# Expert weights loaded in halves, with a fourth down buffer, in a two-layer encoder trunk

## The diff under test

Each gate-up buffer becomes two halves by k (half j holds k tiles 4j to 4j+3 of both experts). Each half has its own load, its own semaphore, its own wait on TensorE and its own release. A source row of 32 KB per partition in one transfer becomes two pieces of 8 KB in each of two transfers. There are four down buffers instead of three; the new one lies where `slot_w` and `slot_v` and the first `YK` buffer lay, and the two slot arrays move. Ahead of the last h store stands the down load of pair 2 instead of pair 1's gate-up; pair 1's first half is issued after the store, its second half after the first gather has landed, and then the down load of pair 3. In the loop, the down weights run two pairs ahead of the gate-up weights up to pair 9, and behind the gate-up weights of their own pair from pair 10. All engines but SyncE read the flag ahead of the pairs. Some semaphores are merged.

```diff
+        gu_half = [[units(a + 8 * j, 8).rearrange("p (h x) -> p h x", h=2) for j in range(2)] for a in (18, 42)]
-        dn = [units(a, 8).rearrange("p (h f n) -> p h f n", h=2, f=FE // P) for a in (34, 58, 8)]
+        dn = [units(a, 8).rearrange("p (h f n) -> p h f n", h=2, f=FE // P) for a in (34, 58, 91, 8)]
...
+            def gate_up_load(L, e, j):
+                src = w_gu[L, e, :, :].rearrange("p (h j x) -> p j h x", h=2, j=2)
+                sp.dma_start(gu_half[e % 2][j], src[:, j, :, :]).then_inc(w_gs[e % 2][j], 16)
...
                     if t == NT - 1:
                         sp.wait_ge(p_o, 16 * L + 8)
-                        sp.dma_start(gu[1], w_gu[L, 1, :, :]).then_inc(w_gs[1], 16)
+                        sp.dma_start(dn[2], w_dn[L, 2, :, :]).then_inc(w_ds[2], 16)
                     sp.wait_ge(s_h, NT * (2 * L + 1) + t + 1)
                     sp.dma_start(h_dram[L][t * P:(t + 1) * P, :], HTOK[1][:, t, :]).then_inc(r_hd, 16)
-
+                gate_up_load(L, 1, 0)
+                sp.wait_ge(e_xg[0], 16 * (4 * L + 1))
+                gate_up_load(L, 1, 1)
                 sp.wait_ge(r_lg, 4 * (L + 1))
-                sp.dma_start(dn[2], w_dn[L, 2, :, :]).then_inc(w_ds[2], 16)
+                sp.dma_start(dn[3], w_dn[L, 3, :, :]).then_inc(w_ds[3], 16)
                 sp.dma_start(GAIN[2 * L + 2], gains[2 * L + 2, :, :]).then_inc(ld_gain, 16)
                 for e in range(2, NPAIR):
-                    sp.wait_ge(e_GU, B + e - 1)
-                    sp.dma_start(gu[e % 2], w_gu[L, e, :, :]).then_inc(w_gs[e % 2], 16)
-                    if e > 2:
-                        sp.dma_start(dn[e % 3], w_dn[L, e, :, :]).then_inc(w_ds[e % 3], 16)
+                    for j in range(2):
+                        sp.wait_ge(e_GU, 2 * (B + e - 2) + j + 1)
+                        gate_up_load(L, e, j)
+                    d = e + 2 if e < 8 else e
+                    if d not in (8, 9) or e < 8:
+                        sp.wait_ge(e_D, B + d - 3)
+                        sp.dma_start(dn[d % 4], w_dn[L, d, :, :]).then_inc(w_ds[d % 4], 16)
...
-                sp.dma_start(gu[0], w_gu[L, 0, :, :]).then_inc(w_gs[0], 16)
+                for j in range(2):
+                    gate_up_load(L, 0, j)
...
-            def gate_up_products(out, xT, w):
-                for k in range(KT):
+            def gate_up_products(out, xT, w, j):
+                for n in range(KT // 2):
+                    k = j * (KT // 2) + n
...
                 pe.wait_ge(r_fl, L + 1)
+                more = nc.tensor.value_load(flag[0:1, 0:1], min_val=0, max_val=TOK)
...
-                    pe.wait_ge(w_gs[e % 2], 16 * (8 * L + e // 2 + 1))
...
-                    gate_up_products(pb[2 + e % 2], xgT[e % 2], gu[e % 2]).then_inc(e_GU, 1)
+                    for j in range(2):
+                        pe.wait_ge(w_gs[e % 2][j], 16 * (8 * L + e // 2 + 1))
+                        gate_up_products(pb[2 + e % 2], xgT[e % 2], gu[e % 2], j).then_inc(e_GU, 1)
...
-                more = nc.tensor.value_load(flag[0:1, 0:1], min_val=0, max_val=TOK)
                 with pe.If(more > CAP):
```

More of the change, by code:

```diff
@@ L171, in trunk_program @@
         q_scale = pc[:, 993:1001]
-        gu = [units(a, 16).rearrange("p (h k n) -> p h k n", h=2, k=KT) for a in (18, 42)]
-        dn = [units(a, 8).rearrange("p (h f n) -> p h f n", h=2, f=FE // P) for a in (34, 58, 8)]
-        DN_USES = [len(range(s, NPAIR, 3)) for s in range(3)]
+        gu_half = [[units(a + 8 * j, 8).rearrange("p (h x) -> p h x", h=2) for j in range(2)] for a in (18, 42)]
+        gu = [units(a, 16).rearrange("p (j h k n) -> p j h k n", j=2, h=2, k=KT // 2) for a in (18, 42)]
+        dn = [units(a, 8).rearrange("p (h f n) -> p h f n", h=2, f=FE // P) for a in (34, 58, 91, 8)]
         mc = units(18, 11)
@@ L261, in trunk_program @@
         YK = [units(a, 8).rearrange("p (t d) -> p t d", t=NT) for a in (91, 66)]
-        slot_w = units(91).rearrange("p (t h c) -> p t h c", t=NT, h=2)
-        slot_v = units(92).rearrange("p (t h c) -> p t h c", t=NT, h=2)
+        slot_w = units(74).rearrange("p (t h c) -> p t h c", t=NT, h=2)
+        slot_v = units(75).rearrange("p (t h c) -> p t h c", t=NT, h=2)
         slot_wT = units(99).rearrange("p (t c) -> p t c", t=NT)
@@ L310, in trunk_program @@
         pb = [ctx.enter_context(nc.psum_tensor(f"bank{i}", [P, U], f32)) for i in range(8)]
-        ld_c, ld_p, ld_ab, ld_w4, ld_dist = (sem(n) for n in
-            ("constants_loaded", "params_loaded", "wab_loaded", "w4_loaded", "dist_loaded"))
+        ld_c, ld_p, ld_w4 = (sem(n) for n in ("constants_loaded", "params_loaded", "w4_then_wab_then_dist_loaded"))
         ld_gain = sem("gain_loaded")
@@ L317, in trunk_program @@
         ld_wo = sem("w_out_loaded")
-        ld_rt = sem("router_loaded")
+        ld_rt = sem("router_loaded_then_y_stored")
         s_ss, s_rstd = sem("sumsq_done"), sem("rstd_done")
@@ L355, in trunk_program @@
         r_hd = sem("h_stored")
-        w_gs, w_ds = sems("gate_up_loaded", 2), sems("down_loaded", 3)
+        w_gs = [sems(f"gate_up_loaded{s}_half", 2) for s in range(2)]
+        w_ds = sems("down_loaded", 4)
         e_xg = sems("expert_gathered", 4)
@@ L370, in trunk_program @@
             "attn_out", "attn_copied"))
-        st_y = sem("y_stored")
         X_DONE = [0, 8, 24, 32, 48]
@@ L395, in _ @@
             sp.wait_ge(f_ps, F_SPEC + 10)
-            sp.dma_start(wab, w_ab[:, :, :]).then_inc(ld_ab, 16)
+            sp.dma_start(wab, w_ab[:, :, :]).then_inc(ld_w4, 16)
             sp.wait_ge(c_oc, 8)
@@ L428, in moe_loads @@
                     sp.wait_ge(e_D, NPAIR * (L + 1) - 1)
-                    sp.dma_start(gu[0], w_gu[L, 0, :, :]).then_inc(o["w"], 16)
+                    for j in range(2):
+                        src = w_gu[L, 0, :, :].rearrange("p (h j x) -> p j h x", h=2, j=2)
+                        sp.dma_start(gu_half[0][j], src[:, j, :, :]).then_inc(o["w"], 16)
                     sp.dma_start(dn[2], w_dn[L, 0, :, :]).then_inc(o["w"], 16)
@@ L433, in moe_loads @@
                         with sp.Fori(lo, NPAIR) as e:
-                            g_src = w_gu[L, bass.ds(e, 1), :, :].rearrange("o p n -> (o p) n")
+                            g_src = w_gu[L, bass.ds(e, 1), :, :].rearrange("o p (h j x) -> (o p) j h x", h=2, j=2)
                             d_src = w_dn[L, bass.ds(e, 1), :, :].rearrange("o p n -> (o p) n")
                             sp.wait_ge(o["pe"], e * 4 + 4 * (r - 1) * NPAIR)
-                            sp.dma_start(gu[0], g_src).then_inc(o["w"], 16)
+                            for j in range(2):
+                                sp.dma_start(gu_half[0][j], g_src[:, j, :, :]).then_inc(o["w"], 16)
                             sp.dma_start(dn[2], d_src).then_inc(o["w"], 16)
@@ L451, in moe_loads @@
                         if s == 1:
-                            sp.wait_ge(e_GU, NPAIR)
+                            sp.wait_ge(e_GU, 2 * NPAIR)
                         sp.dma_start(aw[s], w_qkv[s, :, :, :]).then_inc(ld_wc[s], 16)
             def first_loads(L):
-                sp.dma_start(gu[0], w_gu[L, 0, :, :]).then_inc(w_gs[0], 16)
+                for j in range(2):
+                    gate_up_load(L, 0, j)
                 for s in range(2):
@@ L466, in _ @@
             sp.wait_ge(e_D, NPAIR)
-            sp.dma_start(dist, dconst[:, :].rearrange("p (b k) -> p b k", b=2)).then_inc(ld_dist, 16)
+            sp.dma_start(dist, dconst[:, :].rearrange("p (b k) -> p b k", b=2)).then_inc(ld_w4, 16)
             sp.wait_ge(a_pm, 14)
@@ L475, in _ @@
                 sp.wait_ge(s_h, 4 * NT + t + 1)
-                sp.dma_start(y_out[t * P:(t + 1) * P, :], HTOK[4][:, t, :]).then_inc(st_y, 16)
-            sp.wait_ge(st_y, 16 * NT)
+                sp.dma_start(y_out[t * P:(t + 1) * P, :], HTOK[4][:, t, :]).then_inc(ld_rt, 16)
+            sp.wait_ge(ld_rt, 64 + 16 * NT)
         @block.tensor
@@ L555, in _ @@
                     filter_spectra(2 * (m - 5))
-            pe.wait_ge(ld_ab, 16)
+            pe.wait_ge(ld_w4, 32)
             for t in range(NT):
@@ L875, in _ @@
             out_proj(0, lambda k: OA[:, k, :] if k < 4 else OB[:, k - 4, :])
-            def gate_up_products(out, xT, w):
-                for k in range(KT):
+            def gate_up_products(out, xT, w, j):
+                for n in range(KT // 2):
+                    k = j * (KT // 2) + n
                     for h in range(2):
                         cols = slice(CAP * h, CAP * h + CAP)
-                        i = mm(out[cols, :], xT[:, k, cols], w[:, h, k, :], start=(k == 0), stop=(k == KT - 1))
+                        i = mm(out[cols, :], xT[:, k, cols], w[:, j, h, n, :], start=(k == 0), stop=(k == KT - 1))
                 return i
@@ L931, in down @@
                         pe.wait_ge(e_yd, B + e)
-                    pe.wait_ge(w_ds[e % 3], 16 * (DN_USES[e % 3] * L + e // 3 + 1))
```

(19 more changed lines are left out.)

## The computation

```python
def hier_moe(h, w_group, w_expert, w_gate, w_up, w_down):
    ...  # top-1 of 4 groups, top-2 of its 8 experts -> comb (token, group, expert)
    out = jnp.zeros_like(t)
    for g in range(N_GROUPS):
        hg = jax.nn.silu(jnp.einsum('td,edf->tef', t, w_gate[g])) * jnp.einsum('td,edf->tef', t, w_up[g])
        out = out + jnp.einsum('tef,efd->td', hg * comb[:, g, :, None], w_down[g])
    return out.reshape(B, L, Dm)
```

## Baseline

| | before |
|---|---|
| median of 3 | 1356.1 us (1349.8 to 1358.27) |
| profiled execution's own time, span | 1356.38 us, 1354.5 us |
| TensorE busy | 1157.7 us, 85% |
| granted TensorE clock, mean | 0.93 |
| DMA, mean over the span | 201 GB/s |
| chain that ended last: TensorE, DMA | 65%, 23% |
| of it, gate-up weights | 21% |

### One profiled run, no edit

One profiled execution on the slowest core, in us unless ns is written; L12 is line 12 of the kernel. 1 busy time (PEld: TensorE's weight loads), 2 busy tenths in 40 slices (PEclk: granted clock), 3 DMA queues, 4 the chain that ended last, 5 costly groups with the idle time before them and its releaser, 6 DMA issues.

```text
span 1354.5 us, 14700 instructions
## 1 busy us (share of the span) xinstructions
PE 1157.7 (85%) x6034; PEld 579.9 (43%) x6034; DVE 383.4 (28%) x869; ACT 270.6 (20%) x617; POOL 224.4 (17%) x250
## 2 busy tenths in 40 slices
PE   5999999998689879599778876999999598778884
PEld 3444444666579735333222223446445433222221
DVE  2511220243556423511011116003823411111116
ACT  3111211305343221111111112003711111111111
POOL 1000000242854000111111002002610211111002
PEclk9999999799799989799898998999999699999987
DMA  9211200000000350669999987004400679999974
GB/s 365 82 62 44 83 0 0 0 0 0 2 3 3 146 248 31 257 266 423 425 430 429 432 362 319 0 0 201 192 1 31 263 290 429 430 429 430 428 329 186
DMA packets 26685, 272.68 MB, mean 201 GB/s; under 512 B 7072, under 2 KB 7600, under 8 KB 16688
## 3 DMA queue, kind: packets, MB, share of 16 engines
q1 hardware_dynamic: 17392, 254.82, 45.3%
q0 software_dynamic: 9216, 16.80, 3.3%
HBM read 265.29 MB, written 23.07 MB: 213 GB/s over the span
## 4 chain that ended last, share of the span: by engine, by line
PE 65%; DMA 23%; DVE 5%; ACT 3%; issue 2%; POOL 1%; SPq 0%; POOLq 0%; DVEq 0%; ACTq 0%
DMA arena<-w_gu_dram 21%; PE bank L547 14%; PE bank L881 12%; PE bank L855 8%; PE bank L1012 5%; PE bank L665 3%; PE bank L588 2%; PE bank L889 2%; PE bank L595 2%; PE bank L1033 1%; PE bank L1042 1%; PE bank L531 1%; PE bank L1055 1%; DVE arena L1742 1%; PE bank L1016 1%
## 5 line engine op out<-in xcount | busy, mean ns | idle before, releaser
L881 PE MATMUL bank<-arena 128*64 128x512 f32 x1024 | 257.6, 661 | 59.8 <-DMA arena<-w_gu_dram 50.3
L547 PE MATMUL bank<-arena 128*128 128x512 f32 x448 | 194.7, 594 | 0.7 <-ACT arena L1098 0.7
L881 PEld LDWEIGHTS bank<-arena 128*64 128x64 f32 x1024 | 79.7, 152 | 235.4 <-issue 166.9
L889 PE MATMUL bank<-arena 128*64 128x512 f32 x512 | 116.9, 598 | 19.2 <-ACT arena L1267 19.2
L547 PEld LDWEIGHTS bank<-arena 128*128 128x128 f32 x448 | 84.6, 190 | 107.9 <-issue 106.9
L855 PE MATMUL bank<-arena 128*128 128x512 f32 x256 | 115.9, 606 | 0.0
L1728 DVE TENSOR_TENSOR arena<-arena,bank 128x256 f32<-128x256 f32 x32 | 13.5, 421 | 307.3 <-ACT arena L1263 307.3
L2004 POOL DMA_INDIRECT yk_dram<-arena x30 | 30.2, 1005 | 402.3 <-DVE arena L1734 402.3
L855 PEld LDWEIGHTS bank<-arena 128*128 128x128 f32 x256 | 48.2, 193 | 55.0 <-issue 54.9
L1263 ACT ACTIVATE arena<-bank 128x256 f32<-128x256 f32 x32 | 12.3, 385 | 294.3 <-PE bank L881 294.3
L1012 PE MATMUL bank<-arena 128*128 128x512 f32 x160 | 68.9, 593 | 0.9 <-ACT arena L1098 0.9
(11 more groups left out here) (252 smaller groups left out, 1354.5 us busy)
## 6 DMA issues: line engine op xcount, KB each, us to landing
arena<-w_gu_dram SPq DMA_DIRECT2D x32, 4096.0 KB, 23.0
arena<-w_dn_dram SPq DMA_DIRECT2D x32, 2048.0 KB, 29.0
arena<-w_in_dram SPq DMA_DIRECT2D x7, 2048.0 KB, 8.0
arena<-w_out_dram SPq DMA_DIRECT2D x2, 4096.0 KB, 12.8
arena<-yk_dram SPq DMA_DIRECT2D x16, 512.0 KB, 7.0
arena<-w_qkv_dram SPq DMA_DIRECT2D x3, 2048.0 KB, 18.7
h_dram<-arena SPq DMA_DIRECT2D x8, 512.0 KB, 2.6
arena<-mconst_dram SPq DMA_DIRECT2D x1, 2816.0 KB, 18.5
```

What stands on the lines that cost most here:

```text
L547: i = mm(pb[m % 4][:, :], wchunk[c % 3][:, k, (m % 4) * P:(m % 4 + 1) * P], HT[:, k, :], start=(k == 0), stop=(k == KT - 1))
L881: i = mm(out[cols, :], xT[:, k, cols], w[:, h, k, :], start=(k == 0), stop=(k == KT - 1))
L889: i = mm(pb[5 + c][cols, :], aT[:, f, cols], w[:, h, f, c * U:(c + 1) * U], start=(f == 0), stop=(f == 1))
```

## Forecast, written ahead of the run

The prediction took the saturated stream of expert weights to bound the kernel. 16 us ahead of it, 9.7 us at the last gate-up and 4.3 us from the flag sum to 30 us, less 2 us: 1328 us, range 1312 to 1348.

## Timing with the edit

New time over old: 0.9852, so faster.

| | before | after |
|---|---|---|
| median of 4 | 1354.09 us (1349.8 to 1358.27) | 1333.59 us (1332.24 to 1335.22) |
| ratio to before, 95% interval | | 0.9852 (0.9825 to 0.9879) |
| profiled execution's own time, span | 1356.38 us, 1354.5 us | 1335.22 us, 1333.4 us |
| TensorE busy | 1157.7 us | 1146.6 us |
| granted TensorE clock, mean | 0.93 | 0.947 |

The change saves 20.5 us. In the two profiled executions, the part in front of layer 0's last h store, which the change leaves nearly alone, is 2.1 us longer after it (559.02 against 556.94 us); from that store to the end, 797.6 us have become 774.4 us, 23.2 us less. Over the eight kernels profiled for this document that front part took 553.75 to 559.02 us though no edit is aimed at it, so a single time carries some 5 us that no edit explains.

What follows compares the result with a forecast made beforehand.

Steps and rivals of the forecast that it cites:

- The hole: Idle DMA time ahead of each layer's weight stream; closing it counted as 8 us a layer, 16 us together.
- the load held for the gather: Second half of pair 1's gate-up, held until the first gather has landed; said to give some gain back, no size.
- The three ways to close the hole: Ahead of the stream: fourth down buffer 4.9 us, release by halves about 5, first gather up to 5 sooner; they overlap.
- The saturated rate: In the full weight stream, 428 GB/s before; 2 us taken off the gain for the finer transfers.
- The strongest way to the other side: Pieces a quarter as long lower the saturated rate to 380 GB/s: 56 us longer, 1382 us; slower by over 1%: 0.06.
- The last gate-up: Behind the stream, it starts on its first half before the last bytes land: 4.8 us a layer, 9.7 us for both.
- The flag: Read ahead of the pairs, it removes 3.06 and 1.23 us of issue time before the last gate-ups, 4.3 us.

Runs made afterwards that it cites:

- the halves alone: Kernel before with gate-up weights loaded, released and awaited in halves; its own order, three down buffers, late flag: 1350.47 us beside 1352.54 us.

## Looking back

### Why the prediction was right in direction and range, and the gain smaller than forecast

The prediction took 28 us off the 1356.1 us of the kernel before and named 1328 us; the gain measured is 20.5 us, to 1333.59 us. It said that in each expert stage the DMA stream of weights sets the time, so that only idle DMA time ahead of the stream and work behind it count. That held. The main cause of the gain is the order of the loads around the first gather of token rows: a 2 MB load instead of a 4 MB one ahead of the last store of normalized tokens (h store) that the gather waits for, and half of the next gate-up load held until the gather has landed. With that order alone, put into the kernel before, it took 1338.07 us beside 1352.22 us, 14.2 of the change's 20.5 us, and the idle DMA time in the 70 us behind each layer's last h store (the hole) fell from 12.6 and 13.3 us to 4.2 and 5.6 us.

In the traces the kernel is 23.2 us faster from layer 0's last h store to the end. Of this the stream of gate-up weights ends 14.3 us sooner and the last gate-up ends 14.7 us closer behind it, over both layers; the prediction had 14 us for each. What it put at nothing is the way behind the last gate-up, which grew by 5.8 us. Both 14s are in part luck, as their terms show.

- The hole, counted as 8 us a layer with some given back by the load held for the gather. It was counted too small: with the whole change it closed by 11 and 12 us, to 1.4 us in both layers. The held load gave almost nothing back. It is itself what fills the time of the first gate-up, which starts 14.4 us behind the store instead of 21.0 us in layer 1, and 15.4 instead of 21.4 us in layer 0.
- The three ways to close the hole, put at about 5 us each: the order, the halves, the fourth down buffer. They are not alike. The order alone left 4.2 and 5.6 us of hole, the halves alone 9.1 and 9.8 us, and the halves alone brought 2 us, not told apart from nothing (ratio 0.9978, 0.9954 to 1.0002). The changed kernel without the fourth buffer was 17.9 us faster than before, and with gate-up buffers released and awaited whole 10.7 us, instead of 20.5 us. Once the order has closed most of the hole, the halves still keep the stream full where the fourth buffer's schedule issues no down loads (0.92 of the DMA engines busy for 50 us without them, 1.01 and 1.02 with them).
- The saturated rate, for which 2 us were taken off. This term was mis-sized: 428 GB/s became 422, and over the 214 us in which layer 1's stream was full before (1092 to 1306 us) that is 214 x (428 / 422 - 1) = 3.0 us, about 6 us for both layers. Halves read as pieces of 16 KB instead of 8 KB, all else equal, took 1327.33 us at 426 GB/s, 24.9 us less than the kernel before on its chip, 4.4 us more than the change. The two errors offset each other: 23 us of hole less 6 us of rate, 17 us, stand against 16 less 2; the 3 us between these 17 and the 14.3 us measured at the landing of the last gate-up weights were not traced. The strongest way to the other side, a rate of 380 GB/s (a figure for which the prediction gave no source), was the right mechanism at an eighth of the size.
- The last gate-up, to start on its first half before its last bytes land, put at 9.7 us for both layers (the 9.69 us of layer 1 taken for both; layer 0's took 8.65 us). With the flag, 14 us were forecast at this place and 14.7 us came: the last gate-up ended 11.7 and 10.9 us behind the landing of its weights before, and 4.2 and 3.7 us after. In layer 1 that includes a faster run of the same 32 matmuls, 7.09 us at a granted clock of 1.00 instead of 9.67 us at 0.73.
- The flag, put at 4.3 us from the idle time of 3.06 and 1.23 us ahead of the last gate-ups. The idle time was read rightly, its cause was not: with the flag read late again TensorE stood idle 3.60 us there in layer 1 instead of 2.67 us, so the read is 0.9 us, and what stays stands at the branch. That kernel took 1331.69 us, no longer than with the early read.
- What the prediction left out. With the last gate-up sooner, the path behind it is another: the last down product of layer 1 waits 1.21 us for its weights, and in both layers the combination waits for the scatter of pair 14, which takes 11.4 and 10.88 us to land in the tail of the stream, and for the read-back of its rows. From the last down product to the end of layer 1 it takes 30.8 us instead of 28.6 us, and from it to the first projection of layer 1, in layer 0, 29.3 instead of 26.4 us. The other kernels bear this out: in layer 1 it took 28.6 us before, with the order alone and with the buffers awaited whole, where the read-back was issued 6.4 to 6.9 us ahead of the last down product, but 30.6 to 31.6 us after, with the halves alone, without the fourth buffer and with 16 KB pieces, where it was issued no more than 0.2 us behind the start of that product.

The Trainium skill, page "DMA: Bandwidth & Descriptors", section "Specifications", gives a fabric ceiling of 435 GB/s. The stretch before the change, 428 GB/s at a busy share of 1.01, agrees that no more than a few per cent were left. The Trainium skill, same page and section, puts the least transfer for line rate at 512 B. Here 8 KB pieces ran 1.4% under 32 KB pieces (422 for 428 GB/s), so the measurement goes further than the page of the Trainium skill.

What stays open: the scatter's part in the end was read from the traces alone; no kernel was run in which pair 14's scatter lands sooner, and none without the branch on the flag. Nor was the run with 16 KB pieces on one chip with the change itself: each stands beside the kernel before, and the intervals of the two ratios overlap at their ends (0.9825 to 0.9879, 0.9766 to 0.9851), so the gain from longer pieces rests on the rate more than on the time. The split of the 23.2 us comes from one execution of each kernel.

### What to carry to other kernels

Where a stage is bound by a stream of weights, look for idle DMA time at its start, and first at what stands in the queue ahead of the small transfer that everything waits for: here putting the loads around a 0.5 MB store and the gather behind it in another order was worth 14.2 us, and a fourth buffer, taken out of the changed kernel, some 3 us (17.9 instead of 20.5 us off the kernel before). A load held until that small transfer was through was not lost here; it filled the time that followed. Before splitting a transfer in a saturated stream, see to it that the pieces stay long, and before crediting a saving at the end of the stream, look for what comes next there: here 5.8 us of the saving went to a scatter and its read-back.

### What the runs showed that was not expected

- Pieces of 8 KB instead of 32 KB per partition cost 1.4% of the saturated rate (428 to 422 GB/s, packets of the whole execution from 26685 to 39486); with 16 KB pieces it was 426 GB/s (31294 packets).
- A scatter of 0.5 MB issued when the mean DMA share was already falling (0.76 from 1290 to 1295 us, 0.38 to 1299 and 0.09 to 1303 us) took 10.88 us to land, as long as in the full stream (8.2 to 12.8 us between 1055 and 1100 us). The last down weights, too, landed only at about 1302.5 us. So a low mean share does not say that what is under way is about to land.
- The same last gate-up of 32 matmuls took 7.09 us at a granted clock of 1.00 (2.4 GHz) behind 2.67 us of idle TensorE, and 8.78 us at 0.81 behind 3.60 us with the flag read late. In layer 0 of the changed kernel it took 9.29 us behind 2.75 us; there the clock read 0.50 (1.2 GHz) from 800 to 802 us. What decides between these was not found.
